# A sixth slot of expert weights, evictions moved to VectorE, token rows loaded three tiles ahead, and rows broadcast by the transfer, in a four-layer diffusion backbone

**Profiler page.** How to read it: one execution, slowest core, us unless ns; L and a number is a source line. 1 busy time by engine, 2 the same in 40 slices (tenths; PEclk the granted TensorE clock), 3 DMA queues, 4 the chain that set the end, 5 groups by cost and what they waited for, 6 DMA issues and landing times.

```text
span 9770.6 us, 116201 instructions; the slowest of 8 cores (9508.1 to 9770.6 us)
## 1 busy us (share of the span) xinstructions
PE 5747.4 (59%) x22818; PEld 2174.1 (22%) x23204; DVE 2579.9 (26%) x3951; ACT 3358.0 (34%) x4483; POOL 1681.0 (17%) x1352
## 2 busy tenths in 40 slices
PE   7737773458516543378327858844387157755870
PEld 1112221223112212223112212212232022223320
DVE  0021212232252222222341121113321431224216
ACT  0025661112324341113224744641124146632241
POOL 0011101211141202200242121112110320012105
PEclk9867885579857665589657977766599579976985
DMA  6697676639548786549557557546487464022874
GB/s 210 219 184 107 82 99 139 117 112 304 197 134 108 109 132 123 120 146 302 173 119 107 87 80 103 80 104 130 103 275 229 141 102 69 9 76 80 247 253 145
DMA packets 346234, 1381.89 MB, mean 141 GB/s; under 512 B 113306, under 2 KB 115610, under 8 KB 278906
## 3 DMA queue, kind: packets, MB, share of 16 engines
q0 software_dynamic: 158816, 554.35, 35.4%
q1 hardware_dynamic: 186666, 818.87, 25.2%
HBM read 1815.29 MB, written 618.33 MB: 249 GB/s over the span
## 4 chain that ended last, share of the span: by engine, by line
PE 40%; DMA 24%; DVE 11%; issue 9%; ACT 7%; POOL 4%; PEldq 1%; SPq 1%; another core or an unknown queue 1%; DVEq 0%; ACTq 0%; PEld 0%; POOLq 0%
PE psall L1222 12%; PE psall L836 8%; PE psall L815 5%; DMA xt<-xs_scr 5%; DMA wc_scr<-moe_w_gate 5%; PE psall L841 4%; DMA wbuf<-wc_scr 3%; DMA xt<-x 3%; DMA wc_scr<-moe_w_up 2%; PE psall L440 2%; DMA wm<-w_mod 2%; DVE rscr L478 2%; ACT Ball L822 2%; POOL xr L490 2%; PE psall L453 1%
## 5 line engine op out<-in xcount | busy, mean ns | idle before, releaser
L822 ACT ACTIVATE Ball<-psall 128x1024 bf16<-128x1024 f32 (+3 forms) x1432 | 1349.1, 961 | 426.1 <-PE psall L815 403.8
L1222 PE MATMUL psall<-wbuf,xT 128*128 x3085 | 1014.8, 401 | 212.9 <-issue 150.3
L836 PE MATMUL psall<-Ball,Vb 128*128 128x512 bf16 (+3 forms) x2746 | 915.6, 420 | 100.7 <-ACT Ball L822 53.5
L815 PE MATMUL psall<-qT,kT 64*128 64x512 bf16 (+4 forms) x2832 | 722.5, 422 | 367.3 <-ACT Ball L822 360.8
L480 ACT ACTIVATE rscr<-rscr,small 128x1 f32<-128x1 f32 x140 | 41.2, 294 | 1870.7 <-DVE rscr L479 1509.8
L1041 PE MATMUL psall<-identF,hF 128*128 128x128 f32 x560 | 135.8, 424 | 908.6 <-DVE hF L1032 908.6
L496 PE MATMUL psall<-identF,xt 128*128 128x128 f32 x576 | 138.5, 423 | 891.8 <-POOL xt L491 788.2
L691 PE MATMUL psall<-hT,wring 128*128 128x512 bf16 (+1 forms) x1874 | 522.0, 431 | 199.5 <-DVE S L732 148.6
L1222 PE MATMUL psall<-wbuf,hidT 128*128 x1604 | 515.1, 378 | 59.3 <-issue 36.4
L1228 POOL DMA_INDIRECT xg<-h_scr,lst x201 | 191.0, 950 | 1956.4 <-PE psall L1250 785.0
L841 PE MATMUL psall<-Ball,ones_bf 128*64 128x512 bf16 x2352 | 521.7, 440 | 0.0
(11 more groups left out here) (206 smaller groups left out, 7711.3 us busy)
## 6 DMA issues: line engine op xcount, KB each, us to landing
wbuf<-wc_scr SPq DMA_DIRECT2D x201, 3072.0 KB
wc_scr<-moe_w_gate POOLq DMA_DIRECT2D x128, 1024.0 KB, 16.6
wc_scr<-moe_w_up POOLq DMA_DIRECT2D x128, 1024.0 KB, 9.9
wc_scr<-moe_w_down POOLq DMA_DIRECT2D x128, 1024.0 KB, 10.3
y_scr<-yo SPq DMA_DIRECT2D x201, 512.0 KB
wm<-w_mod SPq DMA_DIRECT2D x48, 2048.0 KB
xs_scr<-xr SPq DMA_DIRECT2D x70, 512.0 KB
cx<-xs_scr SPq DMA_DIRECT2D x70, 512.0 KB
```

The source lines that it names most:

```text
L815: P.pe(lambda e, s_=s_, lhs=lhs, rhs=rhs: e.matmul(ps[b0 + s_][:, c0:c1], lhsT=lhs, rhs=rhs[:, c0:c1], start=True, stop=True), r=names, w= ...
L822: P.act(lambda e: e.activation(out=pt[:, :, c0:c1], in_=src[:, :, c0:c1], func=AF.Exp, scale=scale), r=bn, w=pn)
L836: P.pe(lambda e, s_=s_, lhs=lhs, ob=ob, first=first, last_=last_: e.matmul(ps[obanks[ob]][:, c0:c1], lhsT=lhs, rhs=pt[:, s_, c0:c1], start ...
L1222: ins = e.matmul(out_ap, lhsT=lhsT, rhs=wbuf[:, bass.ds(v + k, 512)], start=start, stop=stop)
```

**Old kernel.**

| | before |
|---|---|
| median of 3 runs | 9712.59 us (9698.48 to 9782.84) |
| the profiled execution's own time | 9772.27 us |
| its span (slowest core, core 6) | 9770.6 us |
| TensorE matmul busy | 5747.4 us (59%) |
| ScalarE busy | 3358.0 us (34%) |
| VectorE busy | 2579.9 us (26%) |
| GpSimd busy | 1681.0 us (17%) |
| mean granted TensorE clock, 8 cores | 0.740 to 0.768 of full speed |
| transfers, mean | 141 GB/s |

**Computes.**

```python
for i in range(DEPTH):
    h_lat = xl * (1.0 + sc1) + sh1              # the same for the context tokens
    kind, j = i % 3, i // 3
    o_lat, o_ctx = mixer_a / mixer_b / mixer_c  # QKV projection, attention, projection w_o
    xl = layer_norm(DEEPNORM_ALPHA * xl + g1 * o_lat, ln_gain[i, 0], ln_bias[i, 0])
    h = xl * (1.0 + sc2) + sh2
    # top-1 of 4 groups, then top-2 of its 8 experts; SwiGLU experts 1024 -> 512 -> 1024
    f_lat = hier_moe(h, w_group, b_group, w_expert, b_expert, w_gate, w_up, w_down)
    xl = layer_norm(DEEPNORM_ALPHA * xl + g2 * f_lat, ln_gain[i, 1], ln_bias[i, 1])
# A: dense grouped-query attention with RMS norm and rotary; B: window of 128 with context keys
# and a sink; C: differential attention. The last layer needs no context outputs.
```

**Modification.**

- Conversions: 6 in flight in place of 3; the rate at which they are issued is changed in each stage (none in the first stage of layer 0, one per tile in the output stage); the mixer weights of layers 1 to 3 are converted too (6 more transfers each), and then loaded as bf16 by SyncE; what a layer still lacks is flushed before routing, as before.
- Rows that are needed on all partitions (gates, LayerNorm gain and bias, router bias, lambdas, sink) come by one broadcasting transfer in place of a load, a matmul against ones and a ScalarE eviction; those of the output stage are loaded before the projections.
- `xt` has 4 buffers, two of them in the space of expert slot 2; `x` rows are loaded three tiles ahead in the output stage and in layer 0. Two in place of three expert slots are filled in the output stage.
- In `build_hT_tile` ScalarE evicts the first PSUM bank and VectorE the second, under separate names.
- A sixth slot of expert weights, filled after routing.
- In the branched blocks two evictions go from ScalarE to VectorE.

```diff
-RING_OF = {"conv": 3}
+RING_OF = {"conv": 6}
...
-NSLOT = 5
-CONV_US = 9.0
+NSLOT = 6
+CONV_US = 8.5
...
-    xt = [alloc("xt%d" % i, [128, D], F32, M0 + 32 * KB + 4 * KB * i) for i in range(2)]
+    xt = [alloc("xt%d" % i, [128, D], F32, o) for i, o in enumerate((M0 + 32 * KB, M0 + 36 * KB, W0 + 48 * KB, W0 + 52 * KB))]
...
-    def bcast_row(dst_fn, n, src_row, dst_names):
-        P.dma("sp", lambda e: e.dma_start(out=xt[1][0:1, 0:n], in_=src_row.rearrange("(o n) -> o n", o=1)), w=["xt1"])
-        for c0 in range(0, n, 512):
-            w_ = min(512, n - c0)
-            P.pe(lambda e, c0=c0, w_=w_: e.matmul(ps[7][:, 0:w_], lhsT=onesF[0:1, :], rhs=xt[1][0:1, c0:c0 + w_], start=True, stop=True),
-                 r=["xt1", "onesF"], w=[PS[7]])
-            P.act(lambda e, c0=c0, w_=w_: e.activation(out=dst_fn(c0, w_), in_=ps[7][:, 0:w_], func=AF.Identity), r=[PS[7]], w=dst_names)
+    prol = [True]
+
+    def bcast_row(dst_ap, src_row, name, r=()):
+        P.dma("sp", lambda e: e.dma_start(out=dst_ap, in_=src_row.rearrange("(o n) -> o n", o=1).broadcast_to([128, src_row.shape[0]])), r=r, w=[name])
...
     def load_gate(i, v):
         for row in range(2):
-            bcast_row(lambda c0, w_, row=row: gb[:, row, c0:c0 + w_], D, md[i][row, v * D:(v + 1) * D], ["gb"])
+            bcast_row(gb[:, row, :], md[i][row, v * D:(v + 1) * D], "gb%d" % row, r=["md%d" % i])
 
     def load_ln(i, j):
-        bcast_row(lambda c0, w_: lnp[:, 0, c0:c0 + w_], D, I["ln_gain"][i, j, :], ["lnp"])
-        bcast_row(lambda c0, w_: lnp[:, 1, c0:c0 + w_], D, I["ln_bias"][i, j, :], ["lnp"])
+        bcast_row(lnp[:, 0, :], I["ln_gain"][i, j, :], "lnp0")
+        bcast_row(lnp[:, 1, :], I["ln_bias"][i, j, :], "lnp1")
...
-            if c % 2 == 0:
+            if c < 4:
                 P.act(lambda e, pin=pin, dst=dst, c=c: e.activation(out=dst, in_=pin, func=AF.Identity,
                                                                     scale=modT[:, sc_slot, c:c + 1],
                                                                     bias=modT[:, sh_slot, c:c + 1]),
-                      r=[PS[pb2 + c // 4], "modT%d" % sc_slot, "modT%d" % sh_slot], w=["hT_%d" % t])
+                      r=[PS[pb2 + c // 4], "modT%d" % sc_slot, "modT%d" % sh_slot], w=["hT_%d_0" % t])
             else:
                 P.dve(lambda e, pin=pin, dst=dst, c=c: e.tensor_scalar(out=dst, in0=pin, scalar1=modT[:, sc_slot, c:c + 1],
                                                                        scalar2=modT[:, sh_slot, c:c + 1], op0=ALU.mult,
                                                                        op1=ALU.add),
-                      r=[PS[pb2 + c // 4], "modT%d" % sc_slot, "modT%d" % sh_slot], w=["hT_%d" % t])
+                      r=[PS[pb2 + c // 4], "modT%d" % sc_slot, "modT%d" % sh_slot], w=["hT_%d_1" % t])
...
-    cvq = [(i, e, q) for i in range(n_layers) for e in range(32) for q in range(3)]
+    KCOLS = {0: 1536, 1: 1536, 2: 3072}
+    wq_s = [None] + [nc.dram_tensor("wq_scr%d" % k, [128, 8 * KCOLS[k % 3]], BF16, kind="Internal").ap() for k in range(1, n_layers)]
+    wo_s = [None] + [nc.dram_tensor("wo_scr%d" % k, [128, 8 * D], BF16, kind="Internal").ap() for k in range(1, n_layers)]
+    cvq = []
+    for i_ in range(n_layers):
+        if i_:
+            wi = [I["a_w_qkv"], I["b_w_qkv"], I["c_w_qkv"]][i_ % 3][i_ // 3].rearrange("(c p) n -> p c n", p=128)
+            wo_i = [I["a_w_o"], I["b_w_o"], I["c_w_o"]][i_ % 3][i_ // 3].rearrange("(c p) n -> p c n", p=128)
+            nk = KCOLS[i_ % 3]
+            for c in range(0, 8, 2):
+                cvq.append((i_ - 1, wq_s[i_][:, c * nk:(c + 2) * nk].rearrange("p (c n) -> p c n", c=2), wi[:, c:c + 2, :], "wqs%d" % i_))
+            for c in range(0, 8, 4):
+                cvq.append((i_ - 1, wo_s[i_][:, c * D:(c + 4) * D].rearrange("p (c n) -> p c n", c=4), wo_i[:, c:c + 4, :], "wos%d" % i_))
+        for ex in range(32):
+            for q in range(3):
+                cvq.append((i_, wc[i_][ex][:, q * 4096:(q + 1) * 4096], wsrc_of(i_)[q][ex], "wc_%d_%d" % (i_, ex)))
     cvt = [0.0]
 
     def conv_one():
-        i, ex, q = cvq.pop(0)
-        src = wsrc_of(i)[q][ex]
-        P.dma("pool", lambda e: e.dma_start(out=wc[i][ex][:, q * 4096:(q + 1) * 4096], in_=src), w=["wc_%d_%d" % (i, ex)], bg=True, ring="conv")
+        _, dst, src, nm = cvq.pop(0)
+        P.dma("pool", lambda e: e.dma_start(out=dst, in_=src, **({"max_dma_last_dim": 4096} if nm[1] == "c" else {})), w=[nm + "_%d" % len(cvq)], bg=True, ring="conv")
+        cvn.setdefault(nm, []).append(nm + "_%d" % len(cvq))
+
+    cvn = {}
 
     def conv_time(i, us):
         cvt[0] += us
         while cvt[0] >= CONV_US:
             cvt[0] -= CONV_US
+            conv_some(i, 1)
...
+    def conv_some(i, k):
+        for _ in range(k):
             if cvq and cvq[0][0] <= i + 1:
                 conv_one()
...
+        if i == 0:
+            wqkv = I["a_w_qkv"][0].rearrange("(c p) n -> p c n", p=128)
+            wo_d = I["a_w_o"][0].rearrange("(c p) n -> p c n", p=128)
+        else:
+            wqkv = wq_s[i].rearrange("p (c n) -> p c n", c=8)
+            wo_d = wo_s[i].rearrange("p (c n) -> p c n", c=8)
...
-        def p1a_a(t):
-            conv_time(i, 5.0 if i == 0 else 0.0)
-            s = t % 2
+        def x_load(t):
             if i == 0:
                 src_d = I["x"][t * 128:(t + 1) * 128, :] if t < 16 else I["ctx"][(t - 16) * 128:(t - 15) * 128, :]
-                P.dma("sp", lambda e, s=s, src_d=src_d: e.dma_start(out=xt[s][:], in_=src_d), w=["xt%d" % s])
+            else:
+                src_d = xs[t * 128:(t + 1) * 128, :]
+            P.dma("sp", lambda e: e.dma_start(out=xt[t % 4][:], in_=src_d), r=["xs_%d" % t], w=["xt%d" % (t % 4)])
+
+        def p1a_a(t):
+            if i == 0:
+                for u in ([0, 1, 2] if t == 0 else [t + 2]):
+                    if u < NTILE:
+                        x_load(u)
...
         P.dma("sp", lambda e: e.dma_start(out=cosT[:], in_=tabd[0]), w=["cosT"])
+        load_gate(i, 2)
+        load_ln(i, 0)
+        P.dma("sp", lambda e: e.dma_start(out=wr[:, :, 0:4], in_=I["moe_w_group"][i].rearrange("(c p) n -> p c n", p=128)), w=["wr0"])
+        P.dma("sp", lambda e: e.dma_start(out=wr[:, :, 4:36], in_=I["moe_w_expert"][i].rearrange("(c p) n -> p c n", p=128)), w=["wr1"])
+        bcast_row(brb[:, 0:4], I["moe_b_group"][i, :], "brb0")
+        bcast_row(brb[:, 4:36], I["moe_b_expert"][i, :], "brb1")
+        if i + 1 < n_layers:
+            load_mod(i + 1)
...
-                P.dma("pool", lambda e, s=s, d0=d0, s0=s0, n=n: e.dma_start(
-                    out=wring[s][:, :, d0:d0 + n], in_=wqkv[:, s0:s0 + n].rearrange("(c p) n -> p c n", p=128)),
+                P.dma("sp" if i else "pool", lambda e, s=s, d0=d0, s0=s0, n=n: e.dma_start(
+                    out=wring[s][:, :, d0:d0 + n], in_=wqkv[:, :, s0:s0 + n]), r=cvn.get("wqs%d" % i, []),
...
-                conv_time(i, 4.5 * n / 512)
+                conv_time(i, 3.2 * n / 512)
...
-                conv_time(i, 1.2)
+                conv_time(i, 0.8)
...
-                P.dma("pool", lambda e: e.dma_start(out=w_o[:], in_=wo_d.rearrange("(c p) n -> p c n", p=128)),
+                P.dma("sp" if i else "pool", lambda e: e.dma_start(out=w_o[:], in_=wo_d), r=cvn.get("wos%d" % i, []),
...
-                               True, n, [4, 5], zb, out_fn, 1.1 * len(kcs) * n / 512)
+                               True, n, [4, 5], zb, out_fn, 1.5 * len(kcs) * n / 512)
...
-        load_gate(i, 2)
-        load_ln(i, 0)
-        P.dma("sp", lambda e: e.dma_start(out=wr[:, :, 0:4], in_=I["moe_w_group"][i].rearrange("(c p) n -> p c n", p=128)), w=["wr0"])
-        P.dma("sp", lambda e: e.dma_start(out=wr[:, :, 4:36], in_=I["moe_w_expert"][i].rearrange("(c p) n -> p c n", p=128)), w=["wr1"])
-        bcast_row(lambda c0, w_: brb[:, c0:c0 + w_], 4, I["moe_b_group"][i, :], ["brb"])
-        bcast_row(lambda c0, w_: brb[:, 4 + c0:4 + c0 + w_], 32, I["moe_b_expert"][i, :], ["brb"])
+        for u in range(3):
+            x_load(u)
+
         def p3_a(t):
-            conv_time(i, 16.0)
+            conv_some(i, 1)
             lat = t < 16
-            s = t % 2
-            if i == 0:
-                src_d = I["x"][t * 128:(t + 1) * 128, :] if lat else I["ctx"][(t - 16) * 128:(t - 15) * 128, :]
-            else:
-                src_d = xs[t * 128:(t + 1) * 128, :]
-            P.dma("sp", lambda e, s=s, src_d=src_d: e.dma_start(out=xt[s][:], in_=src_d), r=["xs_%d" % t], w=["xt%d" % s])
+            s = t % 4
+            if t + 3 < n_tok_tiles:
+                x_load(t + 3)
...
         load_hrow(0)
-        for ex in range(3):
+        for ex in range(2):
...
         conv_flush(i)
+        load_static(2)
         load_static(3)
         load_static(4)
         load_gate(i, 5)
         load_ln(i, 1)
         route(n_tok_tiles, NB)
+        load_static(5)
         moe(NB, i)
...
```

(57 more changed lines are left out.)

7 lines of the change are left out of this document (3 added, 4 removed).

**After the run.** The median fell from 9747.7 us (4 runs, 9698.5 to 9787.3) to 9057.8 us (4 runs, 8987.0 to 9161.3). The ratio is 0.93, with a 95% interval of 0.912 to 0.948. I had said 8450 us, at best 8150 and at worst 8850 us.

What follows compares the result with a forecast made beforehand. In the output stage, one row load per tile, queued behind earlier tiles' stores on SyncE, was taken as the bound. All terms: 9712 - 1310 = 8400 us; with a little off the gain for denser transfers, 8450 us, range 8150 to 8850 us.

Steps and rivals of the forecast that it cites:

- the conversions ahead of the experts: Before routing, layers 0 and 1: about 19 and 24 conversions left to flush, first weight loads behind broadcasts; +120 us.
- the output stage: Row loads three tiles ahead save 8 us on each of 70 tiles, -560 us; first row load put first, -120 us.
- the expert stage: Waits for expert weights, some 330 us of the chain: one more slot and evictions in branches give -120 us.
- the first stages: First stages of the layers, with split evictions and no conversions: -130 us.
- projections and attention: Row broadcasts issued earlier, hidden in four layers, -200 us; lower conversion rate and six in flight, -200 us.
- routing's rows: Routing: the same broadcasts stand ahead of ScalarE's and TensorE's part; -100 us.
- the rival that I had named: All cores' transfers saturate memory, removed waits return as longer transfers, flush fully exposed; near 9750 us; 0.03 for within 1%.
- The term for the first tiles: Output stage head: 49.5 us wait read as first row load behind three expert loads; putting it first gives -120 us.

**Why the prediction was wrong.**

The direction was right, and the time was 608 us above the forecast of 8450 us and 208 us above the end of its range. Point by point, in stages of core 0, where the sum was to be -1310 us and was -654 us (its own span, 9557.9 to 8903.6 us). The terms fell short by 269 us (the conversions ahead of the experts), 178 us (the output stage), 96 us (the expert stage), 65 us (the first stages), 41 us (projections and attention) and 14 us (routing's rows); 8 us came from the start of the kernel, on which the forecast had no term.

**The main cause: the conversions of fp32 weights into bf16 copies that are left for the end of the output stage now hold up the experts.** I had counted them nearly right, 19 in layer 0 and 24 in layer 1 (20 and 23 were issued), and put them at +120 us together with the first weight loads, as "partly longer than routing", with no working for the figure. In fact GpSimd issues the first gather of token rows only after the last of them, and the gather then lands behind six conversions in flight. TensorE waits 179.7 us for that gather in layer 0 and 237.9 us in layer 1, and 14.8 and 11.9 us in layers 2 and 3, where nothing is left to convert; before, it waited 5.3 us in layer 0. The stage from the last router logits to the first expert block went from 85 to 231 us and from 89 to 290 us. The step that failed is this term: routing without them takes 66 and 60 us (layers 2 and 3), so they cost 231 - 66 = 165 us and 290 - 66 = 224 us, 389 us in place of at most 120. Even by my own 8 us each, 43 of them are 344 us, and two routings of 85 and 89 us can hide 174 of it, which leaves 170. Two sizes were off besides. Each costs 9.5 us in steady state, not 8 us, which I had read from three of them in 24 us (the nine behind these took 91 us, 10.2 us each), and 11.6 to 12.6 us when the stage is divided by their number; 12 MB of expert weights are loaded in the same stage. And routing had become shorter, 60 to 66 us, by a term of my own sum. That the wait is the gather's behind the conversions is read from the order on one queue, on all eight cores and against two layers without it; it was not tested by removing them.

I also overlooked what the count held. Six of the 20 and six of the 23 are the next layer's mixer weights, which this change added to the list and which no expert block reads: 5 MB in layer 0 and 8 MB in layer 1. At 9.0 us of all transfer engines per MB that is some 47 and 75 us of the two waits, an estimate, as no run left them out.

**Projections and attention gained nearly what was forecast, but the transfer engines are full there now.** I took the conversions there as a wait in GpSimd's queue, which a lower rate and six in flight would take away. In the projections that holds: 167 and 190 us became 120 and 130 us in layer 2, and all projection and attention stages together gained 359 us, against 400 in the forecast (200 for the row broadcasts, 200 for the conversions). Of the 359, the stretch between the last attention matmul and the first of w_o, where the broadcasts had stood, gave 137, since in layer 2 it kept 79 of its 92 us; all the rest together gave 222. But the 16 transfer engines are now 0.97 to 0.99 busy in these stages of layers 0 to 2, where they had been 0.63 to 0.81 busy, and each MB written takes 9.0 us of them in place of 6.8. In layer 2, where the differential attention was to issue more conversions (133 in place of 115 in the stage), the first attention pass grew from 480 to 528 us, and the second fell from 538 to 528 us. So the rival that I had named, that the time stays near 9750 us because waits come back as longer transfers and the conversions left over stand exposed in full, was half true; my range left it no room. Whether the dearer MB comes from the packets (2048 in place of 8192 bytes) or from six conversions in flight on every core stays open.

**The output stage: the mechanism right, the count wrong.** The row loads three tiles ahead took away VectorE's wait of 10.9 us per tile in layer 1, and about 8 us of each tile's 25 went in layers 0 to 2, as forecast: 17.06 us now. But I multiplied what layer 1 shows by all 70 tiles, and with 120 us for the first tiles' loads expected 680 us. It was 502 us. The 16 tiles of layer 3 had only 0.9 us of that wait each before, and took 17.1 us each before and after, where I had counted 8 us for each, 128 us. No conversion ran there, so the wait seems to come with the conversions (not tested), and one layer's rows did not stand for the others. The term for the first tiles was met in sum: up to the second tile the four layers gained 147 us, some 123 of them beside the 8 us per tile, against 120. But it was not the 49.5 us wait of layer 1 that vanished: waits of 27 and 16 us for other transfers stand in its place.

**Routing's rows.** Broadcasting the gates and gains by transfer in place of TensorE and ScalarE took 21 and 22 us from routing in the layers 2 and 3, some 86 us in four if layers 0 and 1 gained as much, near the 100 us forecast.

**The expert stage.** I took the share of the weight loads in the chain of waits that ends last, 330 us, for time that could be had, and counted 120 us for a sixth weight slot and two evictions moved to VectorE. TensorE's own waits for weights before were only 12.2, 10.0, 4.1 and 25.5 us in the four layers, 52 us in all; a share of the chain is not a sum of waits on the limiting engine. The four stages gained 24 us. The chain now names the stores of the results (`y_scr<-yo`, 4%) in place of the loads.

**The first stages.** Layer 0 gained 75 us, of which its missing conversions and the loads ahead are not parted. Layers 1 to 3 lost 10 us together, where I had expected a gain from splitting the evictions by bank, 130 us with layer 0's. Instead VectorE's work beside GpSimd's became slower, 51.5 us in 15 tiles of layer 1 (last section); besides, the first projection weights of layer 1 come later, since SyncE first issues the broadcasts and router weights (the experts' router weights and the row of group biases alone take 8.0 and 8.5 us to issue).

**What to carry to other kernels.**

Background work that is rationed by stage has to be balanced over the whole stretch to the point where it is needed: count the pieces still left there, multiply by their cost with everything else that moves then, and look at what stands behind them in the same queue, since a small urgent transfer behind six large ones can wait for all of them (here 35 to 78 us to land, against 9 us). Before counting a removed wait as gain, look at the transfer engines' share in that stage and at a layer in which the suspected cause is absent; both were in the trace before. And take from a chain's share only what the limiting engine itself waits for.

**What the runs showed of the hardware that I had not expected.**

VectorE's fp32 operations with two inputs in SBUF get slower when they run beside GpSimd's. In the combine stage of the kernel before, ScalarE and VectorE took turns on `hT`, and VectorE stood idle. VectorE's groups on core 0, from 2638 to 2856 (busy, mean ns | idle before):
```profile
L509 DVE TENSOR_SCALAR hT<-psall,modT 128x128 bf16<-128x128 f32 x69 | 28.3, 411 | 75.5 <-ACT hT L504 70.9 <-PE psall L496 4.6
...
L568 DVE SCALAR_TENSOR_TENSOR yg<-yg,wts 128x1024 f32<-128x1024 f32 x15 | 19.3, 1285 | 1.7
L570 DVE TENSOR_TENSOR yg<-yg,gb 128x1024 f32<-128x1024 f32 x15 | 18.4, 1225 | 1.6
```
After, from 2410 to 2610:
```profile
L585 DVE SCALAR_TENSOR_TENSOR yg<-yg,wts 128x1024 f32<-128x1024 f32 x15 | 47.4, 3162 | 1.7
L587 DVE TENSOR_TENSOR yg<-yg,gb 128x1024 f32<-128x1024 f32 x15 | 41.8, 2785 | 1.6
L505 DVE TENSOR_SCALAR hT<-psall,modT 128x128 bf16<-128x128 f32 x64 | 26.0, 407 | 5.2
```
The idle time of 75.5 us fell to 5.2 us, and the two operations, same shapes, went from 1285 and 1225 to 3162 and 2785 ns, 51.5 us more in 15 tiles. They start earlier in a tile than they did and now fall on GpSimd's operations. Before, they began when GpSimd was done (timeline, core 0):
```profile
2738.87 2.34 POOL L491 TENSOR_TENSOR xt<-xt,lnp 128x1024 f32<-128x1024 f32 x1
...
2741.87 1.28 DVE L568 SCALAR_TENSOR_TENSOR yg<-yg,wts 128x1024 f32<-128x1024 f32 x1
...
2743.26 1.23 DVE L570 TENSOR_TENSOR yg<-yg,gb 128x1024 f32<-128x1024 f32 x1
```
After's timeline:
```profile
2503.29 2.85 POOL L486 TENSOR_TENSOR xt<-xt,lnp 128x1024 f32<-128x1024 f32 x1 [4.49 <-ACT xt L484]
2504.05 3.16 DVE L585 SCALAR_TENSOR_TENSOR yg<-yg,wts 128x1024 f32<-128x1024 f32 x1
2506.28 3.13 POOL L487 TENSOR_TENSOR xt<-xt,lnp 128x1024 f32<-128x1024 f32 x1
2507.32 3.17 DVE L587 TENSOR_TENSOR yg<-yg,gb 128x1024 f32<-128x1024 f32 x1
2509.56 1.94 PE L492 MATMUL psall<-identF,xt 128*128 128x128 f32 x8 [11.89 <-POOL xt L487]
2509.56 1.78 POOL L563 DMA_INDIRECT yg<-y_scr,dest  x1 [0.15 <-issue]
2510.59 1.23 DVE L588 SCALAR_TENSOR_TENSOR cx<-cx,yg 128x1024 f32<-128x1024 f32 x1
```
L588, of the same kind and size, takes 1.23 us once GpSimd's two are done. The Trainium skill, in "GPSIMD Engine Reference", section "1. Specifications", says that GpSimd's SBUF interfaces are shared with VectorE, with contention for VectorE's instructions with two SBUF inputs; the trace agrees, with 3.16 against 1.28 us.

The packets of a conversion were the second surprise. With `max_dma_last_dim` at 4096, which looked like a mere limit, each 8192-byte packet of an expert conversion became four of 2048 bytes, and the engines' busy time per MB rose by a third in the same change, from 6.8 to 9.0 us; which part of it the packets have is not shown.
